# HGRN levels: masks released by the query decay into two buffers, context keys decayed last, unread decays left out, products of 64x64

## What was changed

The mask of a level waits for the query decay alone ("decq"), goes to one of two buffers in turn, and for that buffer waits for the products of two levels before. TensorE waits for the key decay itself. In layer 1 the latent keys are decayed ahead of the context keys ("dec", "decx"). At level 128 only the latent queries and the context keys are decayed. Levels 1 to 32 are multiplied as two products of 64 by 64 in place of one of 128 by 128.

```diff
-        QS = unit(12, 4).rearrange("p (h t) -> p h t", h=HEADS)
-        KS = unit(16, 4).rearrange("p (h t) -> p h t", h=HEADS)
+        QS = [unit(i, 4).rearrange("p (h t) -> p h t", h=HEADS) for i in (12, 16)]
...
-                    q, k = QS, KT
+                    q, k = QS[LEVELS.index(L) % 2], KT
+                    if L > 1:
+                        pe.wait_ge(*s_hd.at(("dec", l, L)))
...
+                    w = 64 if 0 < L <= 32 else P
                     for h in range(HEADS):
-                        last = pe.matmul(ps[:, h * P:(h + 1) * P], k[:, h, c * P:(c + 1) * P],
-                                         q[:, h, c * P:(c + 1) * P], start=True, stop=True)
+                        for x in range(0, P, w):
+                            t = slice(c * P + x, c * P + x + w)
+                            last = pe.matmul(ps[x:x + w, h * P + x:h * P + x + w], k[:, h, t], q[:, h, t],
+                                             start=True, stop=True)
...
             def hgrn_decay(l, L):
...
-                dve.wait_ge(*s_hd.at(("dec", l, L)))
+                dve.wait_ge(*s_hd.at(("gate", l, L) if L > 1 else ("decq", l, L)))
...
-                scale(QT, fw, nt, 1)
-                scale(QT, bw, nt, 0)
-                if L < 128:
-                    f = F_AT[L].rearrange("p h (b two) -> p h b two", two=2)
-                    dve.tensor_tensor(F_AT[2 * L], f[:, :, :, 0], f[:, :, :, 1], ALU.mult)
-
-                    dve.wait_ge(*product.at(("hl", l, L, 3 if l == 0 else 1)))
-                scale(KT, fw, T, 0)
-                scale(KT, bw, T, 1).then_inc(*s_hd.up(("dec", l, 2 * L)))
+                nq = nt if L < 128 else LAT
+                scale(QT, fw, 0, nq, 1)
+                scale(QT, bw, 0, nq, 0).then_inc(*s_hd.up(("decq", l, 2 * L)))
+                if L > 1:
+                    dve.wait_ge(*s_hd.at(("decx" if l else "dec", l, L)))
+                if L == 128:
+                    scale(KT, fw, LAT, T, 0)
+                    scale(KT, bw, LAT, T, 1).then_inc(*s_hd.up(("dec", l, 256)))
+                    return
+                f = F_AT[L].rearrange("p h (b two) -> p h b two", two=2)
+                dve.tensor_tensor(F_AT[2 * L], f[:, :, :, 0], f[:, :, :, 1], ALU.mult).then_inc(*s_hd.up(("gate", l, 2 * L)))
+                dve.wait_ge(*product.at(("hl", l, L, 3 if l == 0 else 1)))
+                spans = [(0, T)] if l == 0 else [(0, LAT), (LAT, T)]
+                for t0, t1 in spans:
+                    scale(KT, fw, t0, t1, 0)
+                    last = scale(KT, bw, t0, t1, 1)
+                    last.then_inc(*s_hd.up((("dec", "decx")[t0 > 0], l, 2 * L)))
...
-                pool.wait_ge(*s_hd.at(("dec", l, L)))
+                pool.wait_ge(*s_hd.at(("decq", l, L)))
                 for g in range(nch // 2):
-                    if L > 1:
-                        pool.wait_ge(*product.at(("hl", l, L // 2, 2 * g + 1)))
-                    v = [x[:, :, 2 * g * P:(2 * g + 2) * P].rearrange("p h (c t) -> p h c t", t=P) for x in (QS, QT)]
+                    if L > 2:
+                        pool.wait_ge(*product.at(("hl", l, L // 4, 2 * g + 1)))
+                    v = [x[:, :, 2 * g * P:(2 * g + 2) * P].rearrange("p h (c t) -> p h c t", t=P) for x in (QS[i % 2], QT)]
                     pool.tensor_tensor(*v, m, ALU.mult).then_inc(*s_hm.up(("mask", l, L, g)))
```

More of the change, by code:

```diff
@@ L1716, in hgrn_decay0 @@
                 dve.tensor_tensor(QT[:, :, 0:nt], QT[:, :, 0:nt], FT[:, :, 0:nt], ALU.mult)\
-                    .then_inc(*s_hd.up(("dec", l, 1)))
+                    .then_inc(*s_hd.up(("decq", l, 1)))
             def hgrn_decay(l, L):
@@ L1725, in hgrn_decay, with half, gate, scale @@
                     dve.wait_ge(*product.at(("h128", l, 1, 1)))
-                dve.wait_ge(*s_hd.at(("dec", l, L)))
[L1728 to L1737, removed]
+                dve.wait_ge(*s_hd.at(("gate", l, L) if L > 1 else ("decq", l, L)))
+                def half(a, rows, t0, t1, side):
+                    return a[rows, :, t0:t1].rearrange("p h (b two t) -> p h b two t", two=2, t=L)[:, :, :, side, :]
+                def gate(rows, t0, t1, side):
+                    f = F_AT[L][rows, :, t0 // L:t1 // L].rearrange("p h (b two) -> p h b two", two=2)[:, :, :, side]
+                    return f.unsqueeze(3).broadcast_to([64, HEADS, (t1 - t0) // (2 * L), L])
+                def scale(a, rows, t0, t1, side):
+                    v = half(a, rows, t0, t1, side)
+                    f = gate(rows, t0, t1, 1 - side)
                     if L == 1:
```

## What the kernel has to compute

```python
b = jnp.cumsum(fb, axis=2)
decay = jnp.exp(jnp.where(tri, b[:, :, :, None, :] - b[:, :, None, :, :], -jnp.inf))
scores = jnp.einsum('bhtk,bhsk,bhtsk->bhts', qb, kb, decay)
o = o + jnp.einsum('bhts,bhsv->bhtv', scores, vb)
...
o_ctx_f, st_f = scan_fn(ctx_fwd, init)          # context first
o_lat_f, _ = scan_fn(lat_fwd, st_f)             # then latents, from the context's state
```

## The kernel as it stood

| | before |
|---|---|
| time, median of 3 runs | 1834.06 us (1830.36 to 1840.52) |
| profiled execution, own time | 1836.35 us |
| its span | 1834.6 us |
| PE busy | 1679.5 us (92%) |
| DVE busy | 824.3 us (45%) |
| ACT busy | 693.2 us (38%) |
| POOL busy | 253.8 us (14%) |
| chain that ended last | PE 78%, DVE 10%, ACT 5%, POOL 2% |
| L1582, split of weights on DVE | x136, mean 1293 ns |
| L2165, mask on POOL | x21, mean 2325 ns |

### Profiler output for the unedited kernel

How to read it: one execution, slowest core, us unless ns; L and a number is a source line. 1 busy time by engine, 2 the same in 40 slices (tenths; PEclk the granted TensorE clock), 3 DMA queues, 4 the chain that set the end, 5 groups by cost and what they waited for, 6 DMA issues and landing times.

```text
span 1834.6 us, 23091 instructions
## 1 busy us (share of the span) xinstructions
PE 1679.5 (92%) x9660; PEld 1378.0 (75%) x9660; DVE 824.3 (45%) x1262; ACT 693.2 (38%) x974; POOL 253.8 (14%) x193
## 2 busy tenths in 40 slices
PE   5999889999889999799999999688899878989998
PEld 3778676776467867577777777587788657989998
DVE  2389325544433224533222222468356363465453
ACT  4520313333535523433113321351244555455352
POOL 0033000210240111022002200012002031103030
PEclk9999988899978999899999999889999978989999
DMA  7222213222112133244444443221242312345553
GB/s 325 93 103 106 92 56 128 89 71 86 38 49 75 52 132 118 96 176 155 145 148 151 158 161 138 65 96 48 69 159 71 115 43 92 121 169 180 183 182 107
DMA packets 36439, 212.98 MB, mean 116 GB/s; under 512 B 3888, under 2 KB 7344, under 8 KB 12656
## 3 DMA queue, kind: packets, MB, share of 16 engines
q1 hardware_dynamic: 36336, 211.50, 32.3%
HBM read 209.39 MB, written 2.10 MB: 115 GB/s over the span
## 4 chain that ended last, share of the span: by engine, by line
PE 78%; DVE 10%; ACT 5%; issue 2%; DMA 2%; POOL 2%; SPq 0%; DVEq 0%; ACTq 0%; POOLq 0%
PE ps L955 10%; PE ps L956 10%; PE ps L957 10%; PE ps L516 8%; PE ps L517 8%; PE ps L518 8%; PE ps L494 5%; DVE arena L1740 3%; PE ps L761 3%; PE ps L571 2%; PE ps L791 2%; DVE parts L1582 2%; PE ps L830 2%; PE ps L700 1%; POOL arena L2165 1%
## 5 line engine op out<-in xcount | busy, mean ns | idle before, releaser
L955 PE MATMUL ps<-parts 128*128 128x512 f32 (+1 forms) x1024 | 349.2, 341 | 16.1 <-DVE parts L1558 16.1
L956 PE MATMUL ps<-parts 128*128 128x512 f32 (+1 forms) x1024 | 346.5, 338 | 0.0
L957 PE MATMUL ps<-parts 128*128 128x512 f32 (+1 forms) x1024 | 346.4, 338 | 0.0
L516 PE MATMUL ps<-parts,whi 128*128 128x512 f32 (+1 forms) x928 | 336.4, 362 | 10.3 <-issue 5.4
L518 PE MATMUL ps<-parts 128*128 128x512 f32 (+1 forms) x960 | 334.2, 348 | 0.0
L517 PE MATMUL ps<-parts,whi 128*128 128x512 f32 (+1 forms) x928 | 322.9, 348 | 0.0
L1608 DVE TENSOR_TENSOR parts<-ring,parts 128x1024 fp32r<-128x1024 f32 x128 | 151.1, 1222 | 255.9 <-ACT parts L1209 255.9
L1582 DVE TENSOR_TENSOR parts<-ring,whi 128x1024 fp32r<-128x1024 f32 (+1 forms) x136 | 170.1, 1293 | 176.6 <-ACT whi L1179 176.6
L1209 ACT ACTIVATE parts<-ring 128x1024 fp32r<-128x1024 f32 x128 | 128.5, 1051 | 278.8 <-PE ps L957 270.7
L955 PEld LDWEIGHTS ps<-parts 128*128 128x128 f32 x1024 | 196.3, 192 | 47.1 <-issue 27.5
L1179 ACT ACTIVATE whi<-ring 128x1024 fp32r<-128x1024 f32 (+1 forms) x136 | 134.8, 1042 | 231.0 <-DMA ring<-in_w_in 132.1
(11 more groups left out here) (246 smaller groups left out, 2174.1 us busy)
## 6 DMA issues: line engine op xcount, KB each, us to landing
ring<-in_w_ff SPq DMA_DIRECT2D x64, 1024.0 KB, 4.8
ring<-in_w_in SPq DMA_DIRECT2D x60, 1024.0 KB, 5.0
ring<-in_w_mod SPq DMA_DIRECT2D x40, 1024.0 KB, 4.8
arena<-in_w_mod SPq DMA_DIRECT2D x8, 1024.0 KB, 21.1
ring<-in_w_branch SPq DMA_DIRECT2D x32, 256.0 KB, 5.4
ring<-in_w_out SPq DMA_DIRECT2D x8, 1024.0 KB, 5.0
arena<-in_tables_rt SPq DMA_DIRECT2D x2, 1280.0 KB, 5.4
X<-in_x SPq DMA_DIRECT2D x2, 1024.0 KB, 8.3
```

Of the source, the lines that this page charges most:

```text
L516: pe.matmul(ps[0:m, 0:n], w_hi[:, k, c], x_hi[:, k, 0:n], start=(k == 0), stop=False)
L955: pe.matmul(ps[:, 0:nt], w_hi[:, k, c], x_hi[:, k, 0:nt], start=(k == 0), stop=False)
L956: pe.matmul(ps[:, 0:nt], w_hi[:, k, c], x_lo[:, k, 0:nt], start=False, stop=False)
L957: last = pe.matmul(ps[:, 0:nt], w_lo[:, k, c], x_hi[:, k, 0:nt], start=False, stop=(k == kt - 1))
```

## On the chip

Slower: a run takes 0.51% more time than it did.

| | before | after |
|---|---|---|
| time, median of 20 runs each | 1835.18 us (1821.91 to 1843.12) | 1843.88 us (1841.25 to 1846.51) |
| ratio after to before, 95% interval | | 1.0051 (1.0035 to 1.0068) |
| span of the profiled execution | 1834.6 us | 1842.4 us |
| PE busy | 1679.5 us | 1671.8 us |
| DVE busy | 824.3 us | 851.6 us |

What follows compares the result with a forecast made beforehand. VectorE was taken to limit the first layer's HGRN stage, a chain through all three engines the second's. Terms -1.5 - 4 - 2.5 - 1.2 + 6 - 4 = -7 gave 1827 us against 1834; range 1810 to 1848 us.

Steps and rivals of the forecast that it cites:

- VectorE and GpSimd exclude each other when both work from SBUF: HGRN stages: splits of 1.2 us and masks of 2.1 us, two each, issued together, appeared to end one after the other.
- In the likeliest case one of two masks slips in between, +6 us net in the first layer: Ahead of first-layer key decays, one mask costs VectorE 2.1 us where it lost about 1.1: +6 us over six levels.
- The way named as the strongest to slower: Both masks precede the key decays at every level; VectorE loses about 3 us net per first-layer level, ending near 1848 us.
- In the second layer half of the 8.5 us of waiting for masks goes, -4 us: Second layer's HGRN stage: the earlier mask removes half of TensorE's 8.5 us of waiting for masks, -4 us.
- Products on neighbouring output partitions overlap, a level takes about 2 us, -1.5 and -4 us: 64x64 products: a level falls from 3.84 to about 2 us, saving 1.5 us in the first layer, 4 in the second.
- Dead decays, -2.5 and -1.2 us: Ahead of the last cross products: leaving out dead decays halves 4.92 us, -2.5 us, and about -1.2 in the second layer.
- mask terms: Effects of the earlier mask: +6 us over six levels of the first layer, -4 us in the second.

## Looking back

### Why the prediction was wrong

*VectorE and GpSimd exclude each other when both work from SBUF.* Right, and it is the main cause. Released by the query decay, the masks met VectorE's key decays: two of them took 6.2 us instead of 2.45 at levels 2 to 32 of the first layer, four half-sized ones 4.75 us instead of 2.80 in the second. With the early release as the only change the kernel took 1855.12 us against 1836.22, +18.9 us, and its two HGRN stages grew by 16.6; with everything but the early release it took 1826.08 against the 1843.88 of the whole change, and the stages shrank by 17.5; with the early release kept and only the placing moved in front of the key decays, 1829.90, and the stages shrank by 14.9. Beside the placing, which takes its data from PSUM, a pair of masks took its usual 4.2 us with the masks released late, and the placing its usual 2.6. The Trainium skill, page "SBUF — State Buffer", section "Who interferes with whom", states that a VectorE instruction with two SBUF inputs contends with a GpSimd instruction that reads SBUF and that the loser is blocked, not throttled. The traces agree, 6.2 us against 2.45, and 2.6 against 2.6 for the placing, which reads only its mask from SBUF.

*In the likeliest case one of two masks slips in between, +6 us net in the first layer.* This is the step that failed. Both came in at five of the six levels, and at level 1 the key decays took 4.86 us. Key decays of the first layer grew by 21 us in all (2.4 us once and 3.8 us five times); what VectorE no longer lost to masks at other places (3.4 us of waits, about 2.6 of stretched weight splits), 1.0 us of waits for products and 2.1 us of decays left out came off, and the stage grew by 11.8 us, from 82.7 to 94.5. The one meeting that the forecast had read, two weight splits and two masks issued together, was 4.30 us long for the splits against 2.35 alone, one mask in between; it did not show what a second meeting would do. The way named as the strongest to slower, both masks at every level and about 1848 us, is what happened, and the two stages grew by 15.0 us. The kernel's 1843.88 us is below that because the profiled execution gained about 7 us outside the stages, 4.2 of them between 217 and 443 us; the forecast had no term for that.

*In the second layer half of the 8.5 us of waiting for masks goes, -4 us.* Wrong for the same reason. The waits for masks fell to 0.5 us, and TensorE waited 11.5 us for the key decays instead, which the masks had held up. The stage grew from 64.8 to 68.0 us.

*Products on neighbouring output partitions overlap, a level takes about 2 us, -1.5 and -4 us.* The duration was right at the first two levels, 2.08 us where it had been 3.73 and 3.84, and with the small products alone the kernel took 1827.33 us, -8.9 us, more than forecast. That the gain reached the size forecast was luck: the two stages shrank by only 0.5 and 0.3 us, and about 10 us came between 217 and 443 us, behind the first layer's stage, where the granted clock was 0.81 to 0.85 over 40 us before and 1.00 with the small products. That the products cause this was not isolated, and executions of the unchanged kernel differed in their granted clock as well (0.940 to 0.952). The Trainium skill, page "TensorEngine Tiling (Array Packing)", section "Key Properties", states that different tiles can load weights and multiply in parallel. The trace agrees: 64 records of 64 columns took 2.08 us where 32 of 128, the same number of columns, took 3.7 to 3.8.

*Dead decays, -2.5 and -1.2 us.* The four decays ahead of the last cross products went from 4.92 to 2.80 us in the first layer and from 3.84 to 2.80 in the second. But the keys of the second layer, split into latents and context, cost 2.80 us a level instead of 2.45 where nothing met them, over seven levels as much as was saved there and more; the two together came to about -1.3 us, not resolved.

So the sum missed by the size of its mask terms: +6 and -4 were forecast, +2 together, and the release alone measured +18.9. Against it stood -8.9 from the products and about -1.3 from the rest.

### What to carry to other kernels

Before a GpSimd instruction is released earlier, look up which VectorE instruction will then be running. Where both read two operands from SBUF, they took turns in these traces, and the time went to VectorE, which limits the first layer's stage and kept TensorE waiting in the second's. Try to put it beside VectorE work that reads PSUM, by the order of VectorE's own instructions: here moving the placing ahead of the key decays was worth 14 us for no instruction more or less. And where one trace shows the exclusion but not who wins, count the loss in full in the likeliest case.

### What the runs showed of the hardware

- A waiting GpSimd instruction got its turn between two VectorE instructions that followed each other with no wait in between, at five of six levels of the first layer and all six of the second (key decays 6.2 us instead of 2.45, 4.75 instead of 2.80). Ahead of the second layer's first level it did not: two weight splits ran 2.35 us through, and the mask issued 0.2 us after their start took 4.19 us. Who wins is not settled by these runs.
- Half the partitions did not soften it: two key decays on 64 partitions were held up by two masks on 128 for 3.8 us, two weight splits on 128 partitions by one mask for 1.95 (4.30 us instead of 2.35).
- The granted clock of a stretch behind the changed stage differed between kernels whose program there is the same (mean 0.91 to 0.96 from 217 to 443 us), and with it the time of the same instructions: from 3.6 us more to 10.4 us less than in the kernel before. With only the mask's release changed it was 0.66 from 340 to 360 us, with TensorE busy in 20.00 of these 20. What sets it is open.
